# Experts written out instead of looped, clock-keeping products, a later scan, and a reordered router in a hybrid SSD/GLA + mixture-of-experts block

### Which function is being tuned?

```python
h = h + hybrid_mixer(rms_norm(h, mix_norm_w), w_in, ..., w_out)   # proj = u @ w_in ... mixed @ w_out
h = h[:, 16:]
t = rms_norm(h, ffn_norm_w).reshape(256, 1024)
logits = t @ w_router + b_router
top_logits, top_idx = lax.top_k(logits, 4)
gates = softmax(top_logits)
for each expert e, over the tokens that chose it:
    gate, up = split(t_e @ w_gate_up[e] + b_gate_up[e])           # w_gate_up[e]: 1024 x 2048
    gate, up = minimum(gate, 7.0), clip(up, -7.0, 7.0)
    y_e = ((up + 1) * gate * sigmoid(1.702 * gate)) @ w_down[e] + b_down[e]   # w_down[e]: 1024 x 1024
out = rms_norm(h + sum of gates * y_e, final_norm_w)
```

### What does the change do?

1. TensorE's loop over turns of experts becomes 32 experts written out. SyncE keeps its loop.
2. The first expert's first chunk is used in two halves with a marker behind each, and its slot is filled again in two loads of 1 MB; one of the gathers moves between the halves.
3. 16 products that nothing reads are put ahead of the first transposes, and 6 ahead of the first small projection.
4. VectorE's scan for the decays moves behind the taps of convolution chunk 19; the exponentials that need it and the remaining decay move one step later.
5. The w_out panels 13 to 15 run for token group 0 first, then for group 1; the turning of the rows and group 0's router products stand between the last three products of group 1. The products that nothing reads behind the router change from 3 of 416 columns to 4 of 256.

```diff
@@ SyncE
+            e, i = NSLOT // CHUNKS, NSLOT % CHUNKS
+            for half, freed_by in enumerate((first_half_t, used)):
+                sp.wait_ge(freed_by, 1)
+                rows = slice(2 * half, 2 * half + 2)
+                sp.dma_start(slots[0].rearrange("p (k n) -> p k n", k=4)[:, rows, :],
+                             chunk_source(e, i).rearrange("p (k n) -> p k n", k=4)[:, rows, :]).then_inc(landed[0], 16)
             with sp.Fori(0, TURNS) as r:
-                for q in range(CHUNKS * TURN):
+                for q in range(1, CHUNKS * TURN + 1):
                     next_fill(r, q)
-            for q in range(CHUNKS * NE - NSLOT - CHUNKS * TURN * TURNS):
+            for q in range(1, CHUNKS * NE - NSLOT - CHUNKS * TURN * TURNS):
                 next_fill(TURNS, q)
@@ TensorE, start
             pe.wait_ge(consts, 4)
+            def keep_busy(times):
+                for _ in range(times):
+                    mm(bk[7][:, 0:P], ident[:, :], ident[:, :], start=True, stop=True)
+            keep_busy(16)
...
+            keep_busy(6)
             pe.wait_ge(low_v, 5)
@@ TensorE, w_out and router
-            for k in range(16):
-                ...
+            for k in range(13):
+                for half in range(2):
+                    for t in range(2):
+                        last = out_rows(k, t, half)
+                    last.then_inc((half_t, wo_t)[half], 1)
+            for k in range(13, 16):
+                for half in range(2):
+                    last = out_rows(k, 0, half)
+                    if k == 15:
+                        last.then_inc(tile_t, 1)
+            for k in range(13, 16):
+                last = out_rows(k, 1, 0)
+            last.then_inc(tile_t, 1)
+            turn_rows(0)
+            out_rows(13, 1, 1).then_inc(wo_t, 1)
             turn_rows(1)
-            turn_rows(2)
+            out_rows(14, 1, 1).then_inc(wo_t, 1)
             pe.wait_ge(router_in, 32)
             logits(0, 0)
+            out_rows(15, 1, 1).then_inc(wo_t, 1)
+            logits(0, 1)
+            turn_rows(2)
             turn_rows(3)
-            logits(0, 1)
             logits(1, 0)
             logits(1, 1).then_inc(lg_t, 1)
-            for i in range(3):
-                mm(bk[1][:, 0:PACK], ident[:, :], minmask[:, :], start=True, stop=True)
+            for i in range(4):
+                mm(bk[1][:, 0:SEQ], ident[:, :], minmask[:, 0:SEQ], start=True, stop=True)
@@ TensorE, first chunk of the first expert
-                gate_up_chunk(chunk, 0)
-                first_gather(range(4, KC)).then_inc(gath_t, 1)
+                w = chunk.rearrange("p (k n) -> p k n", k=2)
+                for k in range(2):
+                    for up in range(2):
+                        last = gate_up(k, w, up)
+                    last.then_inc((first_half_t, used)[k], 1)
+                    if k == 0:
+                        first_gather(range(4, KC)).then_inc(gath_t, 1)
@@ TensorE, experts
-            with pe.Fori(0, TURNS) as r:
-                for j in range(TURN):
-                    one_expert(r * TURN + j, 0, lambda i: chunk_ready(r, j, i), False)
-            for j in range(NE - TURN * TURNS):
-                e = TURN * TURNS + j
-                one_expert(e, 0, lambda i: chunk_ready(TURNS, j, i), e == NE - 1)
+            for e in range(NE):
+                one_expert(e, 0, lambda i: chunk_ready(e // TURN, e % TURN, i), e == NE - 1)
@@ ScalarE
-            act.wait_ge(dec_v, 7)
-            a.activation(gb, ga, ACT.Exp, scale=1.0 / TAU).then_inc(dec_a, 1)
-            a.activation(gc, ga, ACT.Exp, scale=-1.0 / TAU).then_inc(dec_a, 1)
             for n in range(QQ, NPJ):
                 if n not in GLA_STEPS:
                     high_halves(n + 2)
+                if n == QQ:
+                    act.wait_ge(dec_v, 7)
+                    a.activation(gb, ga, ACT.Exp, scale=1.0 / TAU).then_inc(dec_a, 1)
+                    a.activation(gc, ga, ACT.Exp, scale=-1.0 / TAU).then_inc(dec_a, 1)
...
-                if n == 22:
+                if n == 23:
                     act.wait_ge(dec_v, 9)
@@ VectorE
             conv(18)
-            dve.wait_ge(dec_v, 6)
-            v.tensor_tensor_scan(ga, resets, gc, 0.0, ALU.mult, ALU.add).then_inc(dec_v, 1)
             next_low(18)
             conv(19)
             for g in range(2):
                 dve.wait_ge(cb_t, g + 1)
                 v.tensor_copy(cb[:, g, :], bk[4 + g][:, 0:PACK]).then_inc(cb_v, 1)
+            dve.wait_ge(dec_v, 6)
+            v.tensor_tensor_scan(ga, resets, gc, 0.0, ALU.mult, ALU.add).then_inc(dec_v, 1)
...
+                if n in (20, 21):
+                    for g in range(3 * (n - 20), 3 * (n - 19)):
+                        xs_rows(g)
                 if QQ <= n < KK:
...
-                if n in (20, 21):
-                    for g in range(3 * (n - 20), 3 * (n - 19)):
-                        xs_rows(g)
-                if n == 21:
+                if n == 22:
                     remaining_decay()
...
             weigh(0)
             weigh(1)
+            weigh(2)
             turned(0)
-            weigh(2)
+            mean_of(0)
+            rstd_of(0)
             weigh(3)
-            mean_of(0)
             turned(2)
-            rstd_of(0)
             turned(3)
```

More of the change, by code:

```diff
@@ L153, in hybrid_moe_kernel @@
         uh = over("uh", [P, KC, T], F32R, u_at)
-        xnT = over("xnT", [P, KC, SEQ], F32, u_at)
+        xnT = over("xnT", [P, 2, KC, P], F32, u_at)
         tmp = u_tmp[:, KC * T:].rearrange("p (a n) -> p a n", a=2)
@@ L360, in hybrid_moe_kernel @@
         first_t = sem("first_t")
+        first_half_t = sem("first_half_t")
         xg_rest = sem("xg_rest")
@@ L455, in in_first_sweep, with landed_count @@
             return c % NSLOT, c // NSLOT + 1
+        def landed_count(slot, fill):
+            return 16 * fill + (16 if slot == 0 and fill >= 2 else 0)
         def first_sweep_fills(slot):
@@ L899, in logits, with out_rows @@
                 for k in range(4 * part, 4 * part + 4):
-                    last = mm(bk[0][:, t * NE:(t + 1) * NE], xnT[:, k, t * P:(t + 1) * P], wr[:, k, :],
+                    last = mm(bk[0][:, t * NE:(t + 1) * NE], xnT[:, t, k, :], wr[:, k, :],
                               start=(k == 0), stop=(k == KC - 1))
                 return last
-            for k in range(16):
+            def out_rows(k, t, half):
                 n = NPJ + k
@@ L907, in _ @@
                 pe.wait_ge(ml_g, k + 1)
[L909 to L920, removed]
-                        last.then_inc(tile_t, 1)
-                    if i == 3:
-                        last.then_inc(wo_t, 1)
+                pe.wait_ge(*((wl_v, n - FIRST + 1), (wl_g, upper_halves(n)))[half])
@@ new lines, in out_rows @@
+                cols, toks = slice(half * 512, (half + 1) * 512), slice(t * P, (t + 1) * P)
+                return split_mm(bk[4 + 2 * t + half][:, :], (mh[:, k % 8, toks], ml[:, k % 8, toks]),
+                                (wh[:, b, cols], wl[:, b, cols]), False, False, True)
+            for k in range(13):
[3 more added lines that the diff above has]
+                    last.then_inc((half_t, wo_t)[half], 1)
@@ L997, in chunk_ready @@
             def chunk_ready(r, j, i):
-                slot, fill = in_first_sweep(CHUNKS * j + i)
-                pe.wait_ge(landed[slot], r * (16 * CHUNKS * TURN // NSLOT) + 16 * fill)
+                c = CHUNKS * j + i
+                if isinstance(r, int):
+                    c += r * CHUNKS * TURN
+                slot, fill = in_first_sweep(c)
+                pe.wait_ge(landed[slot], landed_count(slot, fill))
                 return slots[slot]
             def chunk_again(p, e, i):
-                pe.wait_ge(landed[i], e * 16 + (p * NE * 16 + 16 * (first_sweep_fills(i) - NE + 1)))
+                pe.wait_ge(landed[i], e * 16 + (p * NE * 16 + landed_count(i, first_sweep_fills(i)) + 16 * (1 - NE)))
                 return slots[i]
@@ L1280, in turned @@
                 act.wait_ge(xt_t, 2)
-                copy(xnT[:, 4:8, 0:P], bk[1][:, :].rearrange("p (k n) -> p k n", k=4)).then_inc(xt_a, 1)
+                copy(xnT[:, 0, 4:8, :], bk[1][:, :].rearrange("p (k n) -> p k n", k=4)).then_inc(xt_a, 1)
             def take_root(t):
@@ L1738, in turned @@
                 dve.wait_ge(xt_t, i + 1)
-                v.tensor_copy(xnT[:, 4 * half:4 * half + 4, t * P:(t + 1) * P],
+                v.tensor_copy(xnT[:, t, 4 * half:4 * half + 4, :],
                               bk[i][:, :].rearrange("p (k n) -> p k n", k=4)).then_inc(xt_v, 1)
```

### What does the profiler show before the change?

How to read it: one execution, slowest core, us unless ns; L and a number is a source line. 1 busy time by engine, 2 the same in 40 slices (tenths; PEclk the granted TensorE clock), 3 DMA queues, 4 the chain that set the end, 5 groups by cost and what they waited for, 6 DMA issues and landing times.

```text
span 1211.1 us, 17738 instructions
## 1 busy us (share of the span) xinstructions
PE 1145.2 (95%) x7198; PEld 536.9 (44%) x7198; DVE 347.3 (29%) x848; ACT 231.5 (19%) x475; POOL 93.8 (8%) x98
## 2 busy tenths in 40 slices
PE   6989999999999899998999989999799997999996
PEld 6989788863333233332333323333233332333332
DVE  6877866642112011210221102111111111111112
ACT  5755556630001000100100000000000000000002
POOL 3323025700000000000000000000000000000000
PEclk9999999989999899999999989999999998999999
DMA  9444259679999999999999999999999999999960
GB/s 314 164 139 140 71 206 354 263 290 404 428 429 427 424 410 429 427 429 425 428 425 428 427 412 416 429 428 426 426 418 429 427 428 413 417 429 426 429 294 36
DMA packets 46372, 440.89 MB, mean 364 GB/s; under 512 B 7050, under 2 KB 7124, under 8 KB 21716
## 3 DMA queue, kind: packets, MB, share of 16 engines
q1 hardware_dynamic: 45988, 438.74, 87.5%
q0 software_dynamic: 304, 0.92, 0.2%
HBM read 438.60 MB, written 1.05 MB: 363 GB/s over the span
## 4 chain that ended last, share of the span: by engine, by line
PE 84%; DVE 7%; issue 4%; ACT 4%; DMA 0%; POOL 0%; SPq 0%; ACTq 0%; DVEq 0%; POOLq 0%
PE bank L977 34%; PE bank L1055 19%; PE bank L969 5%; PE bank L686 4%; PE bank L688 4%; PE bank L687 4%; PE bank L986 3%; PE bank L993 3%; DVE u_tmp L1843 2%; PE bank L1045 2%; PE bank L960 2%; ACT u_tmp L1322 2%; DVE u_tmp L1848 1%; DVE u_tmp L1852 1%; DVE u_tmp L1845 1%
## 5 line engine op out<-in xcount | busy, mean ns | idle before, releaser
L977 PE MATMUL bank<-early,reg_s 128*64 128x512 f32 x832 | 203.5, 624 | 27.9 <-issue 27.3
L1843 DVE TENSOR_SCALAR u_tmp<-bank 128x512 f32<-128x512 f32 x32 | 22.1, 691 | 689.7 <-PE bank L977 689.7
L977 PE MATMUL bank<-ring,reg_s 128*64 128x512 f32 x800 | 177.2, 595 | 0.0
L977 PEld LDWEIGHTS bank<-early,reg_s 128*64 128x64 f32 x832 | 60.2, 141 | 166.1 <-issue 166.0
L1116 ACT ACTIVATE reg_s<-bank 128x128 f32<-128x128 f32 (+8 forms) x144 | 57.3, 421 | 347.9 <-PE bank L1055 245.9
L1322 ACT ACTIVATE u_tmp<-u_tmp 128x512 f32<-128x512 f32 x32 | 20.2, 630 | 530.4 <-DVE u_tmp L1843 530.4
L977 PEld LDWEIGHTS bank<-ring,reg_s 128*64 128x64 f32 x800 | 55.2, 137 | 119.6 <-issue 119.6
L686 PE MATMUL bank<-uh,wh 128*128 128x272 f32 (+1 forms) x352 | 105.0, 298 | 0.4 <-DVE reg_c L1482 0.4
L688 PE MATMUL bank<-uh,wl 128*128 128x272 f32 (+1 forms) x352 | 101.0, 287 | 0.0
L687 PE MATMUL bank<-ul,wh 128*128 128x272 f32 (+1 forms) x352 | 100.9, 287 | 0.0
L977 PE MATMUL bank<-last_slots,reg_s 128*64 128x512 f32 x416 | 92.1, 595 | 0.0
(11 more groups left out here) (278 smaller groups left out, 1204.2 us busy)
## 6 DMA issues: line engine op xcount, KB each, us to landing
early<-in_w_gate_up_dram SPq DMA_DIRECT2D x52, 2048.0 KB, 14.2
ring<-in_w_gate_up_dram SPq DMA_DIRECT2D x50, 2048.0 KB, 14.5
ring<-in_w_down_dram SPq DMA_DIRECT2D x26, 2048.0 KB, 14.0
last_slots<-in_w_gate_up_dram SPq DMA_DIRECT2D x26, 2048.0 KB, 15.2
early<-in_w_down_dram SPq DMA_DIRECT2D x26, 2048.0 KB, 14.3
last_slots<-in_w_down_dram SPq DMA_DIRECT2D x12, 2048.0 KB, 16.0
ring<-in_w_in_dram SPq DMA_DIRECT2D x11, 2048.0 KB, 8.0
ring<-in_w_out_dram SPq DMA_DIRECT2D x4, 2048.0 KB, 8.5
```

The source lines that it names most:

```text
L977: last = mm(bk[up][half * SLOTS:(half + 1) * SLOTS, :], xg[:, k, :], w[:, k % 2, up * D + half * 512:up * D + (half + 1) * 512], start=Fal ...
L1843: v.tensor_scalar(by_hidden_tile(gateS), hidden_rows(bk[0][:, :]), LIMIT, None, ALU.min).then_inc(clip_v, 1)
```

### How fast was the old version?

| | |
|---|---|
| time, median of 3 runs | 1211.57 us (1209.8 to 1214.71) |
| the profiled execution's own time | 1212.84 us |
| span of the profile | 1211.1 us |
| TensorE (matmul) busy | 1145.2 us, 95% |
| VectorE / ScalarE / GpSimd busy | 347.3 / 231.5 / 93.8 us |
| DMA moved | 440.89 MB, mean 364 GB/s over the span |
| chain that ended last | TensorE 84%, VectorE 7%, issue 4%, ScalarE 4% |

### Faster or slower?

The kernel now needs 2.4% less time.

The changed kernel takes 1183.25 us (median of four runs, 1181.14 to 1184.91) against 1211.61 us before: a ratio of 0.9762, 95% interval 0.9737 to 0.9788. It is 28.4 us faster; 38.6 us were forecast, and the range of 1161 to 1185 us holds it. The profiled execution took 1181.14 us, with a span of 1179.4 us.

The account below looks back on a forecast made before the run. Expert loads at 428 GB/s were to bind: the last lands near 1159 instead of about 1171 us (lull about 7, scan 2.42, guess 3); half of 7.04 us of products and 10.4 us of closing work give 1173 us, range 1161 to 1185.

Parts of the forecast that it names:

- Written out, the experts lose the pauses: TensorE's loop over experts: writing it out removes turns costing at least 43 us of 627.6, though not all comes back.
- The loads take over, and the last one lands near 1159 us: Expert weight loads: 452 GB/s needed, 428 delivered, so TensorE ends on the last load, near 1159 instead of about 1171 us.
- Behind the last load stand half of the last products, 3.5 us, and the closing work: Kernel's end: after the last load follow half of the last 7.04 us of products and 10.4 us of closing work.
- The scan and the other parts ahead of the experts: 5.4 us: Ahead of the experts: 2.42 us from moving the scan, 3 us guessed for early clock, router's order and halved refill.
- Slower, if straight code pauses as the loop does: Written-out experts: 2.94 us of pause at each of 32, 94 us replacing the 43, giving 1257 us; chance of slower 0.02.

### Why was the prediction right in its range and too hopeful by 10 us?

The main cause of the measured gain: TensorE stood still at each of five turns of its loop over the experts, while its code was brought in again. The kernel before lost about 9.3 us a turn, 46.5 in all (21 experts took 631.15 us where 27.84 each would be 584.64), to two pauses and to products at a lower granted clock (0.70 between 404 and 421 us). The changed kernel does not pause, and its experts start 6.2 us earlier. Only 28.4 us of this come back, since the loads, which run without idle time at about 428 GB/s, then limit the last third of the experts.

- *Written out, the experts lose the pauses.* Right: with the experts written out and nothing else the kernel took 1184.0 us, the same as with the whole change. But the prediction took a pause for the price of a turn, and that is wrong. Eight short products put at the start of the kernel before, with the loop kept, took all pauses away (1177.7 us), and two such products made them worse (1220.4 us). With eight, 26 blocks of instructions were loaded in the whole kernel, with the original placement 70. Of these, 40 came between 400 and 1040 us, while the turns ran, where the loop without pauses loaded none. So it matters where the loop's code lies, and this decides between 1178 and 1220 us.

 The Trainium skill ("Runtime: NRT & Kernel Launch", section "Instruction fetch mechanics") says that instructions come in blocks of 16 KiB, one after the other, and that a taken branch to a target outside the current window of two such blocks stops the engine for a fetch. The traces agree where the loop pauses: 2.94 us of idle time behind the jump back, and a load of 16 KB of instructions at its start (between 407.6 and 408.5 us). They do not agree with two blocks: with all experts written out 59 blocks come in, 33 more for 25 more experts than in the loop without pauses, so five experts are an estimated 6.6 blocks, and yet nothing of that loop is brought in again at its turns. The measurement decides. The same section gives TensorE 128 KiB, by estimate eight such blocks, which is close to what this loop needs with its parts at both ends. That the loop without pauses fits and the others do not is only argued; no run here shows the window itself.

- *The loads take over, and the last one lands near 1159 us.* Right, but for the last few us. An expert needs 12.58 MB, 452 GB/s at TensorE's pace. The DMA engines were busy all the time, at 426 to 429 GB/s, until 1155 us, and the rest of the bytes is 4 us of DMA time behind that; they moved at about half that rate, though, so the last of them came at about 1163 us. With an eighth of each expert's bytes left out (11.0 MB an expert), TensorE waited for no load and the time was 1162.0 us, 21 us less. The Trainium skill ("DMA: Bandwidth & Descriptors", section "Where 436 GB/s comes from") has a ceiling of 435 GB/s for the ports to on-chip memory; the traces' 425 to 430 agree with it. The section also names about 358 GB/s as the limit of the chip's main memory (HBM) for a core; the rates measured here, with one core at work, lie above that.

- *Behind the last load stand half of the last products, 3.5 us, and the closing work.* This step failed. The end hangs on the last expert's last w_gate_up chunk, which landed at 1155.04 us. Behind it come its products, the activation, the turning and all 16 down products, to 1169.02 us: 14 us, not 3.5. The w_down chunks land meanwhile. With three quarters of the last expert's w_down bytes left out the kernel still took 1184.2 us. The difference to the prediction's time for the end of the products, 1169.0 instead of 1162.5 us, is 6.5 of the missing 10 us. Another 1.7 is the time of an execution over its span (1181.14 against 1179.4 us), which the sum left out, and about 2 that the profiled execution was the fastest of four.

- *The scan and the other parts ahead of the experts: 5.4 us.* At the first expert they were 6.2 us (278.51 against 284.69 us); 3 of the 5.4 were a guess, so that it came this near is luck. In the time they could not be told from nothing: 1184.0 us without them, 1183.3 with them. What they did beyond this was not in the prediction: with the loop kept and all of them made, the kernel took 1185.4 us. They move the loop's code, so that it pauses once a turn instead of twice (15.0 us of idle time instead of 27.3), and bring the experts 6 us forward. So each half of the change gives nearly the whole gain, and both together hardly more. For the written-out experts the loads are the floor; with the loop kept no product waits for a load, and the pauses that are left (25.4 us with the slow products) happen to bring it to nearly the same time.

- *Slower, if straight code pauses as the loop does.* It does not: no idle time without a releaser is left in the experts' products.

It stays open why the loop with eight short products ahead is even a little faster than the written-out experts (ratio 0.9704, interval 0.9687 to 0.9721, against 0.9762, 0.9737 to 0.9788), though its first expert starts 6 us later. In the two traces the spans differ by 0.7 us only (1178.7 and 1179.4 us), and that loop was timed on another chip than the experts written out alone (1184.0 us), each beside the kernel before (1212.6 and 1213.5 us). Its loads ran at 429 instead of 427 GB/s from 872 to 1096 us, and it brings in 33 blocks of instructions less; whether these hang together was not tried.

### What carries over to other kernels?

Idle time named "issue" at each turn of a loop, with the count of instruction loads, told here that the loop's code was brought in again. Then try a few instructions more or fewer ahead of it, or a shorter body, which was not tried here; and distrust any comparison of two looping kernels whose code ahead of the loop differs, since the loop's place alone moved this one by 43 us (1177.7 to 1220.4). Before counting a gain of the engine on the chain, work out what rate its transfers would then need, and at the end ask which load the remaining work hangs on; it need not be the last.

### What did the runs show of the hardware?

Two short products far ahead of a loop, which do no work of the kernel, made it 7.8 us slower (1220.4 against 1212.6 us in the runs beside it), and eight of them 35.0 us faster (1177.7). TensorE's idle time without a releaser in the loop went from 27.3 to 34.6 us and to none. Behind two pauses of 2.94 and 1.97 us the next products took up to twice their time (10 records in 4.61 us at 416.26 us, where 16 take 3.58; the granted clock from 404 to 421 us was 0.70), so a pause cost more than its length.
